# The head of the mixture of experts in a two-layer encoder kernel: picked first rows, router on unnormalised tokens, and two value blocks of the second layer computed in the first

## The chip, the cores and the metric

The kernel runs on one core of a Trainium2 chip. The metric is the device time of one execution in microseconds (us); less is better. A comparison of this kernel takes the median over a few executions.

## The reference, cut to what matters

Two layers run over 512 tokens of width 1024; a second sequence, the memory, has 256 tokens. Each layer adds a mixer, a cross-attention over the memory and a mixture of experts (MoE) to the stream, each on an RMS-normalised copy:

```
rms_norm(x, gain) = x * rsqrt(mean(x*x over the width) + 1e-6) * gain

cross-attention:  k, v = split(rms_norm(mem, norm_mem[layer]) @ wkv)      # does not depend on x
                  x += softmax(q k' / 16) v @ wo,  q = rms_norm(x, norm_xattn[layer]) @ wq
MoE:  h = rms_norm(x, norm_ffn[layer])
      group_logits = h @ w_group + b_group      (4)
      expert_logits = h @ w_expert + b_expert   (4 groups of 4)
      each token takes its best group, in it the best 2 of 4 experts, with gates
      y = sum over its 2 experts of gate * (silu(h @ w1[e]) * (h @ w3[e])) @ w2[e]
```

There are 16 experts with 256 hidden features, so 1024 rows (token and expert) are worked on in each layer. With the reference's inputs an expert gets 44 to 85 rows in the first layer and 43 to 87 in the second (counted from the reference itself).

## The kernel before, in words

Everything is float32. The stream `xT` lies feature-major (8 tiles of 128 features by 512 tokens). The large projections of the stream are done as three matmuls on a high and a low part (`project_split_pe`, L290 to L292), of a weight block of 1024 by 256 at a time; SP's queue fetches blocks in a fixed order into a ring of two (`load_blocks`), VectorE or ScalarE makes the high part of a block, and VectorE (`split_weights_dve`, L238) or GpSimd (`split_weights_pool`, L260) the low one. Each engine has one program in a fixed order and waits on semaphores; there is no planner.

**Cross-attention.** Keys and values of the memory are plain float32 projections (`project_pe`, L218 and L221). Layer 0 computes all eight blocks (4 of keys, 4 of values) ahead of its queries. Layer 1 computes six in the gaps of its mixer (`mem_ahead_pe`, L1238), and the last two value blocks after the mixer's output projection: `project_pe(pe, fx + 6, 2, memn[L], M, tokens_out=True)`. Behind them VectorE splits the first query block (L238), and the query projections start.

**Head of the MoE.** The attention's output projection has four blocks. VectorE adds each result to `xT` (L350), ScalarE squares it (L168), TensorE sums the squares over the features by a matmul with ones (`norm_pe`, L180). Then ScalarE makes `rstd` (L174, L175), VectorE writes the normalised stream `hT` in 8 tiles (L187), TensorE computes the 20 router logits feature-major in 8 matmuls (L1896), ScalarE copies them out (L1841), TensorE turns them token-major (L1900), and VectorE runs the chain of small operations that plans the experts' work (L1748 to L1802). Meanwhile TensorE turns `hT` token-major (L1906) and ScalarE copies it to `htok` (L1851).

The plan sorts the 1024 rows by expert into items of 128 rows, so many items for each expert as its rows need; two items make a turn. The first `m_plan` tells SP the experts, the second tells GpSimd each row's place. GpSimd spreads the rows to a DRAM array by 8 indirect DMAs (L2000). When all have landed SP loads the rows of items 0 and 1 (L2029) and TensorE turns them (L1943).

**The turns.** A turn is a loop body: turn the rows (L1943), the hidden layer (`hidden`, L1926), turn it (L1931), the output (`out_half`, L1936). The rows and weights of the next turn are requested by SP when an item's hidden matmuls are done (L2038, L2018), w2 when its output is done (L2023). ScalarE sends the outputs to the same DRAM array, and at the end GpSimd gathers them back (L2005).

Of the kernel before, what the change touches and what calls it, by code (L numbers as in the profile page):

```python
# [14 lines left out]
F32 = mybir.dt.float32  # L15
# [6 lines left out]
P = 128  # L22
D = 1024
T = 512
# [20 lines left out]
C_WTS = C_IOTA + ITEMS  # L45
# [15 lines left out]
B_KV1, B_COUT, B_XA1 = 51, 57, 55  # L61
# [7 lines left out]
def build(nc, wst, moe13, moe2, par_d, con_d, x_d, mem_d, out_d, rows_d, mem1_d):  # L69
    ctx = ExitStack()  # L70
    with ctx:
# [1149 lines left out]
        def mem_ahead_pe(pe, u):  # L1221
# [5 lines left out]
            if part == 0:  # L1227
                if b == 0:
                    pe.wait_ge(S("mem_in"), 48)
# [357 lines left out]
        def xattn_act(act, step, L):  # L1587
# [11 lines left out]
            def out(x):  # L1599
# [5 lines left out]
                act.sem_inc(S("x_o"), 1)  # L1605
# [6 lines left out]
        def xattn_pe(pe, L):  # L1612
# [28 lines left out]
            def out(x):  # L1641
                pe.wait_ge(S("x_pt"), XH * L + x + 1)
                if x == XH - 1:
                    pe.wait_ge(S("x_o"), XH * L + 2)
# [22 lines left out]
            pe.wait_ge(S("x_o"), XH * L + 1)  # L1667
# [3 lines left out]


# [22 lines left out]
        lgT = W[7][0:20, :]  # L1695
# [21 lines left out]
        def item_turns(eng, L):  # L1717

            def load(l):
                return eng.value_load(pairs_i[:, l:l + 1], min_val=2, max_val=ITEMS // 2)  # L1720
            return load(L), (load(0) if L else 0)
        cmp = W[6][:, 0:ITEMS * NE].rearrange("p (i e) -> p i e", e=NE)
        wts = con[:, C_WTS:C_WTS + 4]
        iota = con[:, C_IOTA:C_IOTA + ITEMS]

# [18 lines left out]

        def moe_dve(dve, step, L):
            bge = par[:, PC["bge"] + 20 * L:PC["bge"] + 20 * L + 20]
            dve.wait_ge(S("m_logits"), 3 * L + 2)
            step(nc.vector.tensor_tensor(lg, bank[4][:, 0:80].rearrange("p (t n) -> p t n", n=20),  # L1748
                                         bge.unsqueeze(1).broadcast_to([P, CH, 20]), ALU.add))
# [22 lines left out]
            dve.wait_ge(S("m_exp"), 2 * L + 2)  # L1772
# [6 lines left out]
            dve.wait_ge(S("m_logits"), 3 * L + 3)  # L1779
            cnt = bank[5][:, 64:80]  # L1780
            step(nc.vector.tensor_scalar(nblk, cnt, 0.0, None, ALU.is_gt))
            for b in range(1, CH):
                step(nc.vector.scalar_tensor_tensor(out=nblk, in0=cnt, scalar=float(P * b), in1=nblk, op0=ALU.is_gt, op1=ALU.add))
            step(nc.vector.tensor_tensor_scan(incl_b, ones[:, 0:NE], nblk, 0.0, ALU.mult, ALU.add))
            step(nc.vector.tensor_tensor(rowbase, incl_b, nblk, ALU.subtract))
            step(nc.vector.tensor_tensor(cmp, incl_b.unsqueeze(1).broadcast_to([P, ITEMS, NE]),
                                         iota.unsqueeze(2).broadcast_to([P, ITEMS, NE]), ALU.is_le))
            step(nc.vector.tensor_reduce(emapf, cmp, AX.X, ALU.add))
            step(nc.vector.tensor_scalar(emapf, emapf, float(NE - 1), None, ALU.min))
            step(nc.vector.tensor_copy(emap_i, emapf))  # L1790

            step(nc.vector.tensor_scalar(cmp[:, :, 0], iota, incl_b[:, NE - 1:NE], None, ALU.is_lt))
            step(nc.vector.tensor_reduce(pairs_f[:, 0:1], cmp[:, 0:ITEMS:2, 0], AX.X, ALU.add))
            nc.vector.tensor_copy(smalli[:, 8 + ITEMS + L:9 + ITEMS + L], pairs_f[:, 0:1]).then_inc(S("m_plan"), 1)
            step(nc.vector.tensor_scalar(rowbase, rowbase, float(P), None, ALU.mult))
            step(nc.vector.tensor_tensor(tmp64, bank[5][:, 0:64].rearrange("p (t e) -> p t e", e=NE),
                                         rowbase.unsqueeze(1).broadcast_to([P, CH, NE]), ALU.add))
# [4 lines left out]
            nc.vector.tensor_copy(rows_i, row12).then_inc(S("m_plan"), 1)  # L1802
            dve.wait_ge(S("m_plan"), 2 * L + 2)
# [3 lines left out]
            with dve.Fori(0, turns) as i:  # L1807
                for u in range(2):
                    n = 2 * i + (base + u)
                    dve.wait_ge(S("m_xt_ready"), n + 1)  # L1810
                    for half in range(2):
                        nc.vector.tensor_copy(xgT[u][:, 4 * half:4 * half + 4, :], chunks(xbank[u][half][:, :])).then_inc(
                            S(f"m_xt{half}"), 1)
                for u in range(2):
# [6 lines left out]
                for u in range(2):  # L1821
# [3 lines left out]
                    nc.vector.tensor_copy(ysb[u][:, 0, :], ybank[u][0][:, :]).then_inc(S("m_y0"), 1)  # L1825
            for t in range(CH + 1):
# [12 lines left out]
        def moe_act(act, step, L):  # L1839
            act.wait_ge(S("m_logits"), 3 * L + 1)  # L1840
            nc.scalar.activation(lgT, bank[5][0:20, :], ACT.Copy).then_inc(S("m_exp"), 1)  # L1841
            for t in range(CH):
                if t == 0:
                    act.wait_ge(S("m_routed"), 3 * L + 1)
                    step(nc.scalar.activation(sh, sh, ACT.Exp))
                if t == 2:
                    act.wait_ge(S("m_routed"), 3 * L + 2)
                    nc.scalar.activation(e2, e2, ACT.Exp).then_inc(S("m_exp"), 1)
                act.wait_ge(S("m_tok_ready"), CH * L + t + 1)
                for half in range(2):  # L1850
                    nc.scalar.activation(htok[:, t, half * T:half * T + T], bank[2 * (t % 2) + half][:, :],  # L1851
                                         ACT.Copy).then_inc(S("m_tok"), 1)
# [3 lines left out]
            act.preload_act_table_set(SILU)  # L1856
            with act.Fori(0, turns) as i:
# [4 lines left out]
                for u in range(2):  # L1862
# [5 lines left out]
                    act.wait_ge(S("m_y1"), n + 1)  # L1868
                    dst = rows_d[bass.ds(i * (2 * P) + u * P, P), :]
# [21 lines left out]

        def moe_pe(pe, L):
            wge = par[:, PC["wge"] + 160 * L:PC["wge"] + 160 * L + 160].rearrange("p (k n) -> p k n", k=DT)
            for k in range(DT):
                pe.wait_ge(S("norm_done"), DT * WHOLE[N_FFN[L]] + k + 1)
                mm = nc.tensor.matmul(bank[5][0:20, :], wge[:, k, :], hT[:, k, :], start=(k == 0), stop=(k == DT - 1))  # L1896
# [457 lines left out]
```

## Time and profile before

| | us |
|---|---|
| median of 3 executions | 1922.1 |
| lowest, highest | 1921.89, 1924.26 |
| the profiled execution's own time | 1924.91 |
| its span | 1923.0 |

| engine | busy us | share of the span |
|---|---|---|
| TensorE, matmuls (PE) | 1697.7 | 88% |
| TensorE, weight loads (PEld) | 1230.8 | 64% |
| VectorE (DVE) | 878.2 | 46% |
| ScalarE (ACT) | 501.3 | 26% |
| GpSimd (POOL) | 462.6 | 24% |

How it is read: times in the rows are microseconds from the span's start. A line such as L1926 is a line of the kernel before. A float32 matmul that is not a transpose shows as two records, a transpose as one. "PEclk" is the granted clock of TensorE as a share of its full speed. In the chain of waits, each piece is what the end of the kernel waited for at that moment.

### The profile page before, as it was taken

Reading aid. Unit: us, or ns where it says so; the run is one execution under the profiler, and the core shown is the slowest. Engines: PE = TensorE matmul, PEld = TensorE weight load, DVE = VectorE, ACT = ScalarE, POOL = GpSimd, SP = SyncE. Lnnn points to the kernel's source line nnn. Section 1 sums busy time; section 2 is a strip of 40 time slices with the busy share of each in tenths; the row PEclk is TensorE's granted clock in tenths of the full one; section 3 lists DMA queues with packets and bytes.
Section 4 is the critical chain, followed back from the end, with each engine's and each line's share of the span. In section 5 each row is a group of like instructions: output and inputs, shape, how many; then the busy total and the mean of one; then the engine's idle time right before and its main releaser. Section 6 shows DMA issues by size and latency. Waiting matters only on the chain.

```text
span 1923.0 us, 21107 instructions
## 1 busy us (share of the span) xinstructions
PE 1697.7 (88%) x7932; PEld 1230.8 (64%) x7932; DVE 878.2 (46%) x1346; ACT 501.3 (26%) x870; POOL 462.6 (24%) x288
## 2 busy tenths in 40 slices
PE   7999987699988999957999699989969999669994
PEld 4778775488856877734444588868854686334443
DVE  2878674544455115231222424789960243312223
ACT  4233235544331202210000303344540113100002
POOL 1434340243303012110000144457630031000001
PEclk9999988799989999978999799989989999879997
DMA  5222800000003332029997522211103320199984
GB/s 203 88 73 98 265 2 1 0 1 1 2 1 125 116 110 88 1 77 354 362 365 304 197 88 90 107 44 67 45 25 113 115 81 7 32 354 371 362 344 153
DMA packets 43772, 251.47 MB, mean 131 GB/s; under 512 B 4016, under 2 KB 8624, under 8 KB 26160
## 3 DMA queue, kind: packets, MB, share of 16 engines
q1 hardware_dynamic: 31392, 204.29, 29.3%
q0 software_dynamic: 7696, 29.36, 4.3%
q10 hardware_dynamic: 4608, 16.78, 2.1%
q8 instruction: 51, 0.84, 0.2%
q14 instruction: 25, 0.20, 0.0%
HBM read 207.94 MB, written 40.89 MB: 129 GB/s over the span
## 4 chain that ended last, share of the span: by engine, by line
PE 74%; DVE 13%; ACT 5%; issue 4%; DMA 3%; POOL 2%; DVEq 0%; ACTq 0%; SPq 0%; POOLq 0%
PE banks L1926 12%; PE banks L290 9%; PE banks L292 9%; PE banks L291 9%; PE banks L1936 6%; PE banks L221 4%; PE banks L374 3%; PE banks L393 3%; PE banks L218 2%; PE banks L180 2%; PE banks L1943 2%; PE banks L382 1%; DVE work L499 1%; DVE ring L1307 1%; PE banks L1625 1%
## 5 line engine op out<-in xcount | busy, mean ns | idle before, releaser
L260 POOL TENSOR_TENSOR w_lo<-ring,w_hi 128x2048 fp32r<-128x2048 f32 x46 | 216.6, 4709 | 628.2 <-DVE w_hi L248 586.4
L290 PE MATMUL banks<-x_hi,w_hi 128*128 128x512 f32 x816 | 329.6, 404 | 23.5 <-DVE x_lo L275 15.4
L291 PE MATMUL banks<-x_lo,w_hi 128*128 128x512 f32 x816 | 321.0, 393 | 0.0
L292 PE MATMUL banks<-x_hi,w_lo 128*128 128x512 f32 x816 | 320.9, 393 | 0.0
L1926 PE MATMUL banks<-ring,proj 128*128 128x512 f32 x512 | 226.7, 596 | 0.0
L290 PEld LDWEIGHTS banks<-x_hi,w_hi 128*128 128x128 f32 x816 | 155.5, 191 | 62.1 <-DVE w_lo L238 21.1
L291 PEld LDWEIGHTS banks<-x_lo,w_hi 128*128 128x128 f32 x816 | 155.5, 191 | 35.5 <-issue 3.6
L292 PEld LDWEIGHTS banks<-x_hi,w_lo 128*128 128x128 f32 x816 | 155.2, 190 | 33.2
L1926 PEld LDWEIGHTS banks<-ring,proj 128*128 128x128 f32 x512 | 95.2, 191 | 109.3 <-issue 107.2
L343 DVE TENSOR_TENSOR proj<-banks,rstd 128x512 f32<-128x512 f32 (+1 forms) x78 | 53.5, 688 | 194.5 <-PE banks L292 172.1
L1936 PE MATMUL banks<-ring,work 128*128 128x512 f32 x256 | 115.1, 592 | 0.0
L2005 POOL DMA_INDIRECT proj<-sorted_rows,smalli x16 | 15.8, 984 | 407.5 <-ACTq L1874 403.2
L350 DVE TENSOR_TENSOR xT<-xT,banks 128x512 f32<-128x512 f32 (+1 forms) x32 | 22.0, 688 | 154.4 <-PE banks L292 97.4
L1861 ACT ACTIVATE work<-banks 128x256 f32<-128x256 f32 x32 | 12.3, 384 | 283.1 <-PE banks L1926 283.1
L1943 PE MATMUL banks<-con,proj 128*128 128x128 f32 x256 | 34.3, 292 | 54.5 <-DMA proj<-sorted_rows 54.5
L1936 PEld LDWEIGHTS banks<-ring,work 128*128 128x128 f32 x256 | 47.4, 190 | 53.6 <-issue 53.6
L1817 DVE TENSOR_TENSOR work<-work,banks 128x256 f32<-128x256 f32 x32 | 13.5, 421 | 148.9 <-ACT work L1861 148.9
L430 POOL TENSOR_TENSOR ring<-ring,con 128x512 f32<-128x512 f32 x28 | 35.8, 1278 | 168.6 <-ACT ring L908 112.8
L1478 PE MATMUL banks<-work,ring 128*128 128x128 f32 x448 | 62.0, 285 | 15.3 <-DVE work L1294 9.2
L1478 PEld LDWEIGHTS banks<-work,ring 128*128 128x128 f32 x448 | 58.3, 198 | 23.4 <-issue 19.2
L1943 PEld LDWEIGHTS banks<-con,proj 128*128 128x128 f32 x256 | 31.7, 151 | 62.5 <-DMA proj<-sorted_rows 55.0
L430 POOL TENSOR_TENSOR hT<-hT,con 128x512 f32<-128x512 f32 x35 | 50.6, 1449 | 60.3 <-DVE hT L608 39.1
(409 smaller groups left out, 2857.6 us busy)
## 6 DMA issues: line engine op xcount, KB each, us to landing
ring<-in_wst SPq DMA_DIRECT2D x71, 1024.0 KB, 4.9
ring<-in_moe SPq DMA_DIRECT2D x32, 2048.0 KB, 9.7
ring<-in_moe SPq DMA_DIRECT2D x32, 1024.0 KB, 11.3
proj<-sorted_rows SPq DMA_DIRECT2D x32, 512.0 KB, 4.5
sorted_rows<-proj ACTq DMA_DIRECT2D x32, 512.0 KB, 9.2
sorted_rows<-con POOLq DMA_DIRECT2D x1, 12288.0 KB, 54.8
xT<-in_x SPq DMA_DIRECT2D x4, 512.0 KB, 8.7
out_x<-hT SPq DMA_DIRECT2D x8, 256.0 KB, 2.2
```

The costliest lines, as they stand in the source:

```text
L221: mm = nc.tensor.matmul(bk[:, 0:n], w[:, k, h * P:h * P + P], src[:, k, 0:n], start=(k == 0), stop=(k == DT - 1))
L260: nc.gpsimd.tensor_tensor(w_lo[side(b)][:, :], ring[:, b % RING, :], w_hi[side(b)][:, :], ALU.subtract).then_inc(S("w_split"), 1)
L290: nc.tensor.matmul(bk[:, :], wh[:, t, sl], x_hi[:, t, :], start=(t == 0), stop=False)
L291: nc.tensor.matmul(bk[:, :], wh[:, t, sl], x_lo[:, t, :], start=False, stop=False)
L292: mm = nc.tensor.matmul(bk[:, :], wl[:, t, sl], x_hi[:, t, :], start=False, stop=(t == DT - 1))
L374: mm = nc.tensor.matmul(bank[g][:, c * P:c * P + P], chunks(Cm)[:, c, :], chunks(Tt)[:, c, :], start=True, stop=True)
L393: mm = nc.tensor.matmul(bank[2 + g][:, c * P:c * P + P], chunks(TT)[:, c, :], chunks(X)[:, c, :], start=True, stop=True)
L430: nc.gpsimd.tensor_tensor(chunks(Cm), chunks(MT), over4(lvl[li]), ALU.mult).then_inc(S(f"inv_c{g}"), 1)
L1478: mm = nc.tensor.matmul(sbk[u % 3][:, c * P:c * P + P], chunks(k)[:, c, :], chunks(q)[:, c, :], start=True, stop=True)
L1926: mm = nc.tensor.matmul(bank[2 + u][:, :], xgT[u][:, k, :], w13[u][:, k, :], start=(k == 0), stop=(k == DT - 1))
L1936: mm = nc.tensor.matmul(ybank[u][half][:, :], hidT[u][:, a, :], w2e[u][:, a, half * T:half * T + T], start=(a == 0), stop=(a == 1))
L1943: mm = nc.tensor.transpose(xbank[u][k // 4][:, (k % 4) * P:(k % 4) * P + P], xg[u][:, k * P:k * P + P], ident)
```

## The change

1. The last two value blocks of layer 1 (`B_V1`) are computed in layer 0's MoE head: SP loads the normalised memory and the two weight blocks (3 DMAs of 1 MB) once the attention's outputs are done; `v1_pe` runs between the rank matmuls and the wait for the plan; `v1_act` copies the result and stores it to DRAM. Layer 1 loads it with one DMA of 0.5 MB and omits the two blocks. There VectorE splits the first query block ahead of the last residual of the mixer's output projection.
2. The MoE's norm: `gained_dve` writes `hF = xT * gain` tile by tile as the residuals come. `router_pe` takes, for each tile and each 128 tokens, `hF` (128x128) as stationary operand against the 20 router columns, and the squares against one column of ones, between the blocks of the output projection. The token's rstd is a column (`rcol`, 128x4) and is multiplied into the logits (VectorE) and into `htok` (ScalarE's copy).
3. The plan: item e is expert e for the first 16 items; only what an expert has beyond 128 rows goes to later items. SP loads the weights of experts 0 and 1 during the last blocks of the output projection, ahead of the plan. Rows' places are computed first, the items' experts and the number of turns after them.
4. Turn 0 is written out ahead of the loop. Its rows come not through DRAM: VectorE builds eight 0/1 tiles (`picks`), and TensorE multiplies `htok` by them (32 matmuls of 256 columns), which gives the rows of items 0 and 1 already turned. The spread to DRAM goes on beside it, for the later turns.

```diff
+        def v1_pe(pe):
+            pe.wait_ge(S("mem_in"), 80)
+            pe.wait_ge(S("norm_rstd"), N_FFN[0] + 1)
+            for b in range(2):
+                for h in range(2):
+                    for k in range(DT):
+                        mm = nc.tensor.matmul(bank[6 + b][:, h * M:h * M + M], v1_mem[:, k, h * P:h * P + P], v1_weights[b][:, k, :],
+                                              start=(k == 0), stop=(k == DT - 1))
+                mm.then_inc(S("v1_ready"), 1)
+        def v1_act(act, step):
+            for b in range(2):
+                act.wait_ge(S("v1_ready"), b + 1)
+                step(nc.scalar.activation(v1_out[:, b, :], bank[6 + b][:, :], ACT.Copy))
+            act.dma_start(v1_d, v1_out.rearrange("p a n -> p (a n)")).then_inc(S("mem_in"), 16)
...
+        def gained_dve(dve, L):
+            for t in range(DT):
+                b, half = first_xa[L] + 12 + t // 2, t % 2
+                drain(dve, b, 1, [half], lambda h, i, n, bk: nc.vector.tensor_tensor(xT[:, t, :], xT[:, t, :], bk[:, :], ALU.add))
+                dve.wait_ge(S(f"tile_free{half}"), 2 + b + 1)
+                nc.vector.tensor_scalar(hF[:, t, :], xT[:, t, :], gains("ffn", L)[:, t:t + 1], None, ALU.mult).then_inc(S("norm_done"), 1)
...
             nc.vector.tensor_copy(rows_i, row12).then_inc(S("m_plan"), 1)
+            for t in range(CH):
+                step(nc.vector.tensor_scalar(picks(chosen2, t), first_rows, row12[:, 4 + t:5 + t], None, ALU.is_equal))
+                ins = nc.vector.scalar_tensor_tensor(out=picks(chosen, t), in0=first_rows, scalar=row12[:, t:t + 1],
+                                                     in1=picks(chosen2, t), op0=ALU.is_equal, op1=ALU.add)
+            ins.then_inc(S("m_routed"), 1)
...
+        def router_pe(pe, L, tiles):
+            wge = par[:, PC["wge"] + 160 * L:PC["wge"] + 160 * L + 160].rearrange("p (k n) -> p k n", k=DT)
+            for k in tiles:
+                pe.wait_ge(S("norm_done"), DT * WHOLE[N_FFN[L]] + k + 1)
+                for t in range(CH):
+                    lg_mm = nc.tensor.matmul(bank[4][:, 20 * t:20 * t + 20], chunks(hF[:, k, :])[:, t, :], wge[:, k, :],
+                                             start=(k == 0 and t == 0), stop=(k == DT - 1), skip_group_check=True)
+                pe.wait_ge(S("norm_squared"), DT * N_FFN[L] + k + 1)
+                for t in range(CH):
+                    mm = nc.tensor.matmul(bank[7][:, t:t + 1], chunks(work[:, k, :])[:, t, :], ones[:, 0:1],
+                                          start=(k == 0 and t == 0), stop=(k == DT - 1), skip_group_check=True)
...
+            if L == 0:
+                v1_pe(pe)
             pe.wait_ge(S("m_plan"), 2 * L + 2)
...
+                def rows_picked():
+                    pe.wait_ge(S("m_routed"), 4 * (L + 1))
+                    for k in range(DT):
+                        to = xbank[k // 4][k // 2 % 2][:, (k % 2) * 2 * P:(k % 2 + 1) * 2 * P]
+                        for t in range(CH):
+                            mm = nc.tensor.matmul(to, htok[:, t, k * P:k * P + P], picks(chosen, t), start=(t == 0), stop=(t == CH - 1))
+                        if k % 4 == 3:
+                            mm.then_inc(S("m_xt_ready"), 1)
+                if opens:
+                    rows_picked()
+                else:
+                    rows_turned(0)
+                    rows_turned(1)
+                if L > 0 or not opens:
                     pe.wait_ge(S("m_y0"), n0)
                     pe.wait_ge(S("m_y1"), n0)
+                elif opens:
+                    pe.wait_ge(S("mem_in"), 96)
...
+            turn(0, True)
+            with pe.Fori(1, turns) as i:
+                turn(i, False)
...
+            o_proj = first_xa[L] + 12                      # SP's queue
+            sp.wait_ge(S("w_split"), BEFORE[o_proj + 3] + 1)
+            w13_in(0, 0)
+            sp.wait_ge(S("tile_ready1"), o_proj + 4)
+            w2_in(0, 0)
+            w13_in(1, 1)
+            w2_in(1, 1)
+            sp.wait_ge(S("m_plan"), 2 * L + 2)
...
-                project_pe(pe, fx + 6, 2, memn[L], M, tokens_out=True)
+                    project_pe(pe, fx + 6, 2, memn[0], M, tokens_out=True)       # layer 0 alone
...
-                        norm_pe(pe, N_FFN[L], T, [2 * b - 2, 2 * b - 1])
-                norm_pe(pe, N_FFN[L], T, [DT - 2, DT - 1])
+                        router_pe(pe, L, [2 * b - 2, 2 * b - 1])
+                router_pe(pe, L, [DT - 2, DT - 1])
...
-                    drain_residual(dve, B_COUT)
+                    drain_residual(dve, B_COUT, 3, 0)
+                    split_weights_dve(dve, fx + 8)
+                    drain_residual(dve, B_COUT + 3, 1, 6)
                     split_stream_dve(dve, K_XQ[1], gains("xat", 1))
```

## Rows read from the trace of the kernel before

**Rows 1.** The page: the chain that ended last, by engine.

```profile
PE 74%; DVE 13%; ACT 5%; issue 4%; DMA 3%; POOL 2%; DVEq 0%; ACTq 0%; SPq 0%; POOLq 0%
```

**Rows 2.** The chain of waits, layer 0's MoE head (start us, us, what).

```profile
826.04 3.45 PE banks L180 x8
...
863.02 9.63 DMA sorted_rows<-proj,smalli
872.66 3.19 DMA proj<-sorted_rows
875.89 3.86 PE banks L1943 x16
879.75 10.46 PE banks L1926 x24
...
902.71 10.48 PE banks L1926 x24
```

**Rows 3.** The chain of waits, layer 1's MoE head.

```profile
1649.14 3.45 PE banks L180 x8
...
1702.61 10.34 PE banks L1926 x24
```

**Rows 4.** Timeline of VectorE, layer 0's plan (start, us, engine, line, operation).

```profile
841.71 0.24 DVE L1748 TENSOR_TENSOR small<-banks,par 128x80 f32<-128x80 f32 x1 [5.36 <-PE banks L1900]
...
847.57 0.17 DVE L1770 TENSOR_TENSOR small<-small 128x16 f32<-128x16 f32 x1
...
848.75 0.17 DVE L1781 TENSOR_SCALAR small<-banks 128x16 f32<-128x16 f32 x1
...
852.38 0.22 DVE L1796 TENSOR_TENSOR small<-banks,small 128x64 f32<-128x64 f32 x1
...
853.67 0.17 DVE L1802 CAST smalli<-small 128x8 int32<-128x8 f32 x1
```

**Rows 5.** Timeline of ScalarE, the same stretch.

```profile
842.40 0.21 ACT L1845 ACTIVATE small<-small 128x16 f32<-128x16 f32 x1 [1.27 <-DVE small L1751]
...
854.64 1.28 ACT L1856 ACT_TABLE_LOAD   x1 [6.35 <-DVE smalli L1802]
```

**Rows 6.** Timeline of TensorE: matmuls of 64 columns in layer 0's mixer; transposes.

```profile
416.55 0.56 PE L949 MATMUL banks<-proj,work 128*128 128x64 f32 x4
416.94 1.11 PE L393 MATMUL banks<-ring 128*128 128x128 f32 x8
...
841.53 1.97 PE L1906 MATMUL banks<-con,hT 128*128 128x128 f32 x16
```

**Rows 7.** Groups by shape, VectorE: busy us, mean ns of one.

```profile
L1555 DVE TENSOR_SCALAR work<-work,small 128x256 f32<-128x256 f32 x32 | 9.1, 349 | 0.3
...
L2218 DVE SCALAR_TENSOR_TENSOR proj<-proj,par,rstd 128x256 f32<-128x256 f32 x8 | 3.3, 480 | 0.0
```

**Rows 8.** Layer 1's value blocks: chain; timelines of TensorE, VectorE, SP; DMA issues.

```profile
1505.63 13.83 PE banks L218 x64
...
1523.42 0.79 PE L290 MATMUL banks<-x_hi,w_hi 128*128 128x512 f32 x1 [3.98 <-DVE w_lo L238]
...
1504.42 5.39 DVE L275 SCALAR_TENSOR_TENSOR x_lo<-xT,par,x_hi 128x512 fp32r<-128x512 f32 x8 [1.38 <-ACT x_hi L269]
...
1521.08 2.29 DVE L238 TENSOR_TENSOR w_lo<-ring,w_hi 128x2048 fp32r<-128x2048 f32 x1
...
1486.94 57.10 SPq L2064 DMA_DIRECT2D ring<-in_wst  x7
...
ring<-in_wst SPq DMA_DIRECT2D x71, 1024.0 KB, 4.9
```

**Rows 9.** Windows: stretch, length, busy (x) of PE PEld DVE ACT POOL, PEclk, DMA share, GB/s.

```profile
779.00:826.04 47.04, 47.04 (x201) 37.52 (x200) 8.47 (x11) 6.70 (x11) 9.22 (x2) 1.00 0.00 0
...
1523.40:1528.60 5.20, 5.18 (x12) 4.09 (x13) 1.23 (x1) 0.00 (x0) 2.88 (x1) 0.51 0.65 227
...
902.60:925.60 23.00, 23.00 (x70) 11.21 (x69) 5.59 (x11) 1.96 (x4) 0.00 (x0) 1.00 0.93 355
```

More of the change, by code:

```diff
@@ L1719, in load, with picks @@
             def load(l):
[L1720 removed]
+                return eng.value_load(pairs_i[:, l:l + 1], min_val=NE // 2, max_val=ITEMS // 2)
             return load(L), (load(0) if L else 0)
[L1722 removed]
+        EXTRA = ITEMS - NE
+        cmp = W[6][:, 0:EXTRA * NE].rearrange("p (i e) -> p i e", e=NE)
         wts = con[:, C_WTS:C_WTS + 4]
         iota = con[:, C_IOTA:C_IOTA + ITEMS]
+        first_rows = con[:, C_ROW:C_ROW + 2 * P]
+        rcol, lnc = small[:, 952:956], small[:, 956:960]
+        more, tmp64b = small[:, 960:976], W[7][:, 0:64].rearrange("p (t e) -> p t e", e=NE)
+        chosen, chosen2 = ([W[i][:, :], W[i + 1][:, :]] for i in (8, 10))
+        def picks(buf, t):
+            return buf[t // 2][:, (t % 2) * 2 * P:(t % 2 + 1) * 2 * P]
         def back_bank(t, half):
@@ L1777, in moe_dve @@
             step(nc.vector.tensor_tensor(gate2, gate1, e2, ALU.mult))
[L1779 to L1782, printed above, removed]
+            dve.wait_ge(S("m_logits"), 2 * L + 2)
+            ranks, cnt = bank[5][:, 0:64].rearrange("p (t e) -> p t e", e=NE), bank[5][:, 64:80]
+            step(nc.vector.tensor_scalar(nblk, cnt, float(P), None, ALU.is_gt))
@@ L1788, in moe_dve @@
[L1788 to L1794, printed above, removed]
@@ L1798, in moe_dve @@
+            step(nc.vector.tensor_scalar(rowbase, iota[:, 0:NE], float(P), None, ALU.mult))
+            step(nc.vector.scalar_tensor_tensor(out=tmp64b, in0=ranks, scalar=float(P),
+                                                in1=more.unsqueeze(1).broadcast_to([P, CH, NE]), op0=ALU.is_ge, op1=ALU.mult))
+            step(nc.vector.tensor_tensor(tmp64, ranks, rowbase.unsqueeze(1).broadcast_to([P, CH, NE]), ALU.add))
+            step(nc.vector.tensor_tensor(tmp64, tmp64, tmp64b, ALU.add))
             step(nc.vector.tensor_tensor(pre, tmp64, s1, ALU.mult))
@@ L1805, in moe_dve, with rows_in @@
             base = 2 * before
-            with dve.Fori(0, turns) as i:
+            def rows_in(i):
                 for u in range(2):
@@ L1813, in moe_dve, with products @@
                             S(f"m_xt{half}"), 1)
+            def rows_picked():
+                for half in range(2):
+                    dve.wait_ge(S("m_xt_ready"), base + half + 1)
+                    for u in range(2):
+                        for j in range(2):
+                            src = xbank[half][j][:, :].rearrange("p (k u n) -> p k u n", k=2, u=2)[:, :, u, :]
+                            k = 4 * half + 2 * j
+                            ins = nc.vector.tensor_copy(xgT[u][:, k:k + 2, :], src)
+                        ins.then_inc(S(f"m_xt{half}"), 1)
+            def products(i):
                 for u in range(2):
@@ L1825, in moe_dve @@
                     nc.vector.tensor_copy(ysb[u][:, 0, :], ybank[u][0][:, :]).then_inc(S("m_y0"), 1)
+            rows_picked()
+            products(0)
+            with dve.Fori(1, turns) as i:
+                rows_in(i)
+                products(i)
             for t in range(CH + 1):
@@ L1918, in moe_pe, with turn @@
             pe.wait_ge(S("m_tok"), 2 * CH * (L + 1))
-            with pe.Fori(0, turns) as i:
+            def turn(i, opens):
                 n0, n1 = 2 * i + base, 2 * i + (base + 1)
@@ L1938, in out_half, with rows_turned @@
                     return mm
-                for u in range(2):
+                def rows_turned(u):
                     pe.wait_ge(S(f"m_x{u}"), (i + before + 1) * 16)
@@ L2082, in _ @@
             load_blocks(RING + B_XA0 + 8, 6)
+            sp.wait_ge(S("x_out"), XH)
+            sp.wait_ge(S("mem_in"), 32)
+            sp.dma_start(v1_mem, mem1_rows).then_inc(S("mem_in"), 16)
+            for b in range(2):
+                sp.dma_start(v1_weights[b], wst[(B_V1 + b) * P:(B_V1 + b + 1) * P, :].rearrange("p (k n) -> p k n", n=M)).then_inc(
+                    S("mem_in"), 16)
             moe_sync(sp, 0)
@@ L2323, in pack @@
             kv = blocks(f["xa_wkv"][L])
-            wst += [blocks(f["c_w_in"][0]), kv[:AHEAD], blocks(f["c_w_out"][0]), kv[AHEAD:]]
+            wst += [blocks(f["c_w_in"][0]), kv[:AHEAD], blocks(f["c_w_out"][0])]
+            last = kv[AHEAD:]
         else:
```

144 lines of the change are left out of this document (78 added, 66 removed).

## The prediction

> **What bounds the kernel now.** I read the chain of waits first. TensorE carries 74% of it [rows 1], so a stretch can be shortened in two ways: fewer matmuls where TensorE is busy, or less waiting where it is idle. The windows then say which of the two a stretch is. In the attention's output projection TensorE is busy for the whole 47.04 us at full clock, and VectorE for only 8.47 of them [rows 9]. The turns are the same: 23.0 of 23.0 us busy, with the DMA engines at 0.93 [rows 9]; one turn takes 902.71 - 879.75 = 22.96 us [rows 2]. The head of the MoE is a chain with an almost idle TensorE: from the last sums of squares (826.04) to the first expert matmul (879.75) pass 53.7 us in layer 0, and 1702.61 - 1649.14 = 53.5 in layer 1 [rows 2, 3]. The plan starts 15.7 us into it (841.71) and ends at 853.84 [rows 4]; the spread lands 9.63 us after its last issue at 863.02, the reload takes 3.19, the turning 3.86 [rows 2]. The third place is layer 1's value blocks: 13.83 us of matmuls, 4 us of idle TensorE behind them (the split of the first query block, which VectorE runs last), and then a cold start [rows 8, 9].
>
> I count below from the start of the last sums of squares (826.04 or 1649.14) as zero.
>
> **Router and norm.** Removed from the path: ScalarE's rstd over 512 columns, VectorE's 8 tiles, 8 router matmuls, the copy and the turning, all that lies between 3.45 and 15.7. Added: per layer 8 tiles x 4 token blocks x 2 products x 2 records = 128 records of 20 or 1 columns, each with a 128x128 load. No row has so few columns, so the load should set the pace. The nearest is the 64-column matmul: four records from 416.55 to 416.94, 0.0975 us each; above it stand the 16 transposes of 1.97 us, 0.123 each with their tail [rows 6]. I take 0.10, nearer to the first: 12.8 us, bounds 12.5 and 15.7. It replaces 16 records of 3.45 / 8 = 0.43, 6.9 us [rows 2]. All of it runs where TensorE is the bound, so it costs 5.9 us in full: the sums end at 3.45 + 5.9 = 9.35. The Trainium skill ("TensorE: Matmul & The Clock Gate", LDWEIGHTS (loading the stationary operand)) gives a load as its columns over 1.2 GHz, an estimate of 107 ns here. By it the router would take 13.7 us, 0.9 more in each layer; the 64-column row lies below that figure, so the trace does not agree with it.
>
> ScalarE's two operations on 4 columns cost 0.21 each by the 16-column row [rows 5], with hand-overs 0.55: the plan starts at 9.9 and not 15.7. VectorE's additional 8 tiles of hF (0.7 each at most) lie under the projection, where it is 18% busy [rows 9]; without that cover they would cost 5.4. TensorE turns hF at once; ScalarE's copies still end before the ranks.
>
> **The plan.** One more operation (0.27), then as before 848.75 - 841.71 = 7.04 up to the use of the ranks [rows 4]: 17.2. From there to the rows' places before took 5.1 us with 20 operations. Now there are 16; the 64-column ones take (853.67 - 852.38) / 5 = 0.26, the small ones 0.21 [rows 4]: eight by 0.21, seven by 0.26 and the last cast, 3.7, so places at 20.9 (27.8 before). Then the picks: 4 x (0.349 + 0.480) = 3.3 [rows 7], which may be 2.5 when nothing disturbs VectorE; then nine small operations, 1.9: the plan ends at 26.1. Each engine then reads the number of turns; ScalarE's table load came 0.8 after the plan [rows 4, 5], and layer 1 reads one value more (0 to 0.8, I take 0.3): 26.9 and 27.2.
>
> **Turn 0.** 32 matmuls of 256 columns are 64 records, just as many and as wide as the value blocks: 13.8 us [rows 8], in place of spread, reload and turning. VectorE's copies of the second half are needed only at the fifth expert matmul, 3.4 us on. Layer 1: TensorE has been idle since the ranks (about 17 to 27), so it starts cold. The 16 transposes after the spread took 3.86 [rows 2], where at full clock, by the 1.97 of the same 16 with their tail [rows 6], they would take some 1.8; I add that 2.1. 27.2 + 13.8 + 2.1 = 43.1, against 53.5: **10.4 us less**.
>
> **Layer 0 with the value blocks.** They start when the ranks are done, at 17.1, and take 13.8 [rows 8]: 30.9. The plan's end at 26.9 is then hidden behind them, and the picks run 30.9 to 44.7. TensorE pauses for some 2 us before the ranks (the turning is done at about 14); I add half a cold start, 1.0: 45.7 against 53.7, **8.0 us less**. Queued behind v1_pe are the picks; behind ScalarE's copies its table load, not needed before 52. The store of the result (issued at 32; landing 9.6 at worst, as the spread's [rows 2]) is there at 41.6 and the first expert matmul, which waits for it, does not feel it. The spread: places 20.9, eight issues in 8.9 (854.1 to 863.0), landing 9.6: 39.4. SP needs it only when the first item's hidden matmuls are done, past 50. The 3 MB of loads at 779 fall in a stretch without any DMA (share 0.00 [rows 9]); the experts' weights come ahead of the plan and free the spread of its neighbour.
>
> **Layer 1 without the value blocks.** TensorE ends the sums at 1505.63 and can start the queries if the split is done. Its block is requested at 1486.94, lands 4.9 later [rows 8], and VectorE needs 1.23 for the high part (its one operation in the window from 1523.4 [rows 9]) and 2.29 for the low: 1495.4, when the last block's first half comes. The low parts of the stream (from 1504.42, 0.67 per tile [rows 8]) keep pace with three matmuls of (47.04 - 3.45) / 192 = 0.227 each [rows 9] (half of the norm's 6.9, 3.45, lies inside that window). So the 1523.42 - 1505.63 = 17.8 us go, and with them the cold start: 12 matmuls in 5.2 us at clock 0.51 [rows 9], where warm ones take 2.7, 2.5 more. **20.3 us less.** The second query block is the next to be late: requested at 1502.2, where the last of the four blocks ends, high part at 1511.0 (behind the low parts of the stream, 1509.8), low part by GpSimd 4.6 later (9.22 for two [rows 9]), 1515.7, needed at 1505.6 + 48 x 0.227 = 1516.5.
>
> **Sum.** 8.0 + 10.4 + 20.3 = 38.7 us. The profiled execution took 1924.9, so it would take 1886.2; it lies 2.8 above the median, which gives **1883.4**. The turns stay 8 in each layer: no expert has over 128 rows or none.
>
> **Rivals.**
>
> *The clock falls in the router (14 in 100).* The records of 1 and 20 columns keep the array nearly unused although TensorE issues without a break. If it counts as idle, the last 64 records run at 1.2 GHz and up to 6.4 us more, and each of the two bursts in the projection is followed by a cold dozen of matmuls, 2.5 each [rows 9]. Up to 11.4 per layer; since a fall takes its time I reckon 7, 14 in all: 1897. For it: after 3.98 us without matmuls TensorE went on at clock 0.51 [rows 8, 9], so the grant follows its use. Against it: it still issues and loads all the time, and the transposes of the old head ran at their full pace (16 in 1.97 us) though the copy of the logits had left it idle before them [rows 6]. The Trainium skill ("TensorE: Matmul & The Clock Gate", What's actually happening) has the gate set by how busy the array was of late and idle as its default, which would speak for this; no row here shows loads without columns.
>
> *The value part gives its matmuls alone (10 in 100).* A late split or late low parts leave the 4.0 us of idle and the cold 2.5 where they are: 1883.4 + 6.5 = 1890. For it: the margins of 0.2 and 0.8 us above. Against: layer 0 starts its queries in the same way.
>
> *The head is shorter than I say (8 in 100).* No cold start in either layer (3.1), picks in 2.5 (0.8), records shorter than 0.0975 because a load overlaps with a column-less matmul (at 0.06, 5.1 per layer): 1883.4 - 10 = 1873 at best, 1878 for the first half of it.
>
> *Slower: the turns become bound by transfers.* The 14 turns left in the loops run with the DMA engines 0.93 busy, 21.4 of 22.96 us [rows 9, 2]. If the new phase of turn 0 let their loads collide, so that transfers took over 22.96, each us above counts 14 times; 2.8 more per turn eat the whole gain, and from there the kernel is slower, e.g. 1930 at 3.3. That needs transfers 20% slower in all turns. Against it: requests hang on the same events of the turn as before. 3 in 100. That the gains cancel within 0.2% (the least that a measurement of this kernel can tell from no change, about 4 us): 2 in 100.
>
> **How the numbers follow.** The forecast holds 63 in 100. Its own bounds: router at 0.123 instead of 0.10, 2.9 per layer; reading the values 0.8 more; cold start in full in layer 0, 1.1: 1891 above. Below: no cold start and short picks, 1879. The range takes in the second rival and most of the first, and part of the third: 1876 to 1897. Faster by over 0.2% 0.95, within it 0.02, slower 0.03.
>
> **What would show it.** First expert matmul 43 us after the end of the projection's last sums-equivalent in layer 1 and 46 in layer 0; the router's 64 last records in 6.4 us; places before the plan's end; no idle TensorE between the mixer's output projection and the queries of layer 1, with the clock at 1.00; turns of 22.96. Wrong it would be with a granted clock near 0.5 in the output projection, with the expert matmuls of layer 0 waiting for the store, or with a turn over 23.

## The result, and the profile after

The changed kernel takes 1899.9 us (median of 4, 1893.6 to 1905.6) against 1922.0 before: ratio 0.9889, interval 0.9867 to 0.9911. Taken again with more executions it is 1901.6, ratio 0.9890 (0.9872 to 0.9908). It is 22 us faster, where 38.7 were forecast; 1883.4 was forecast and the range ended at 1897. The direction and the largest term were right; the two heads and the tail were not.

Its profiled execution was the fastest of the four, 1893.63 us. In it layer 0's attention ends 5.5 us sooner than before, in code that the change does not touch; over the profiles of this study that moment moves between 772.9 and 781.0 us. So I compare stages, each from its own start. "Head" is the stretch from the end of the attention to the first expert matmul, "projection" the part of it up to the last matmul of the attention's output projection, "tail" from the last hidden-layer matmul (L1926, now L2008) to the end; "values" from the mixer's output projection in layer 1 to the first scores.

| profile | projection, layer 0 / 1 | head, layer 0 / 1 | values | tail |
|---|---|---|---|---|
| before | 47.1 / 47.1 | 100.8 / 100.5 | 45.7 | 46.2 |
| changed | 54.0 / 52.5 | 97.9 / 96.8 | 25.2 | 50.4 |
| changed, second profile | 54.1 / 57.2 | 97.9 / 101.5 | 25.2 | 50.1 |

The first two rows give -2.9, -3.7, -20.5 and +4.2, in sum 22.9 us. That this is close to the difference of the medians (22.1) is partly chance. The two profiled executions themselves lie 31.3 us apart (1924.9 and 1893.6); 5.5 of the 8.4 outside these stages lie ahead of layer 0's head and 2.9 between the two layers. The second profile gives -2.9, +1.0, -20.5 and +3.9, in sum 18.5: layer 1's head is not shorter in it at all. The turns are unchanged (174.3 from the first to the last hidden matmul, before 174.5).

The chain of waits of the changed kernel, both heads (start us, us, what); it answers to [rows 2, 3]:

```profile
832.72 1.38 PE banks L1971 x8
834.10 1.69 PE banks L1975 x8
843.61 13.91 PE banks L1685 x64
857.52 13.81 PE banks L2033 x64
871.34 10.30 PE banks L2008 x24
...
1629.41 1.69 PE banks L1975 x8
...
1647.99 2.59 issue
1650.58 16.53 PE banks L2033 x64
1667.11 10.30 PE banks L2008 x24
```

L1971 and L1975 are the router, L1685 the value blocks, L2033 the picks, L2008 the expert matmuls. A record is one row of the trace, and a float32 matmul has two. Eight router records take 0.9 us at full clock; the last sixteen take 1.38 and 1.69. Windows of the changed kernel (stretch, length, busy of PE PEld DVE ACT POOL, PEclk, DMA share, GB/s):

```profile
811.16:814.60 3.44, 3.44 (x33) 3.43 (x31) 1.17 (x2) 0.63 (x1) 0.00 (x0) 1.00 0.00 0
814.60:820.00 5.40, 5.40 (x18) 4.31 (x18) 0.00 (x0) 0.00 (x0) 0.00 (x0) 0.68 0.00 0
832.70:835.80 3.10, 3.10 (x18) 3.10 (x18) 0.00 (x0) 0.00 (x0) 0.00 (x0) 0.55 1.02 439
...
1650.50:1654.30 3.80, 3.72 (x9) 3.03 (x10) 0.00 (x0) 0.73 (x1) 1.98 (x3) 0.50 0.97 379
```

The first is a burst of 32 router records in the projection, TensorE busy all the time at 1.00. In the wide matmuls right behind it the granted clock is 0.68: 18 matmuls in 5.4 us, where 24 would fit. The third is the end of the last router burst, at 0.55, and the fourth the start of layer 1's picks behind an idle TensorE, at 0.50. Before, the projection ran at 1.00 throughout [rows 9]. And the places of the value blocks, which answer to [rows 8]:

```profile
1490.72 3.60 PE L181 MATMUL banks<-work,con 128*128 128x512 f32 x8
1493.89 0.66 PE L291 MATMUL banks<-x_hi,w_hi 128*128 128x512 f32 x1
1494.39 0.39 PE L292 MATMUL banks<-x_lo,w_hi 128*128 128x512 f32 x1
```

The queries follow the sums of squares without a pause. Before, the value blocks and an idle TensorE took 17.8 us there, and a cold start followed (matmuls at the lower of the two clocks).

### The profile page after: what moved, and what is told of

The parts are those of the page before. It is cut to its first block, busy times and chain, and to the rows that moved or that the text cites. A ratio compares the mean times of both kernels' runs of the same rounds, so it can differ in the third digit from the quotient of the medians.

```text
span 1891.7 us, 21633 instructions
## 1 busy us (share of the span) xinstructions
PE 1717.5 (91%) x8212; PEld 1272.2 (67%) x8212; DVE 882.7 (47%) x1380; ACT 500.5 (26%) x868; POOL 464.4 (25%) x288
## 4 chain that ended last, share of the span: by engine, by line
PE 77%; DVE 12%; ACT 4%; issue 4%; DMA 1%; POOL 1%; DVEq 0%; ACTq 0%; SPq 0%; POOLq 0%
PE banks L2008 12%; PE banks L291 9%; PE banks L292 9%; PE banks L293 9%; PE banks L2018 6%; PE banks L222 4%; PE banks L375 3%; PE banks L394 2%; PE banks L2033 2%; PE banks L219 1%; PE banks L383 1%; PE banks L2025 1%; PE banks L181 1%; PE banks L1479 1%; PE banks L1625 1%
## 5 line engine op out<-in xcount | busy, mean ns | idle before, releaser
L291 PE MATMUL banks<-x_hi,w_hi 128*128 128x512 f32 x816 | 328.2, 402 | 19.7 <-DVE x_lo L276 15.3
L2008 PE MATMUL banks<-ring,proj 128*128 128x512 f32 x512 | 226.4, 595 | 0.0
L2008 PEld LDWEIGHTS banks<-ring,proj 128*128 128x128 f32 x512 | 94.9, 190 | 109.3 <-issue 107.1
L2109 POOL DMA_INDIRECT proj<-sorted_rows,smalli x16 | 15.6, 977 | 405.5 <-ACTq L1947 401.2
L169 ACT ACTIVATE work<-xT 128x512 f32<-128x512 f32 x40 | 23.7, 625 | 152.2 <-DVE xT L1779 94.3
L249 DVE CAST w_hi<-ring 128x2048 fp32r<-128x2048 f32 x49 | 59.7, 1218 | 7.9 <-DMA ring<-in_wst 7.9
L222 PE MATMUL banks<-hT,ring 128*128 128x512 f32 x128 | 57.0, 605 | 2.9 <-DVE hT L1339 2.9
```

The costliest lines, as they stand in the source:

```text
L222: mm = nc.tensor.matmul(bk[:, 0:n], w[:, k, h * P:h * P + P], src[:, k, 0:n], start=(k == 0), stop=(k == DT - 1))
L249: nc.vector.tensor_copy(w_hi[side(b)][:, :], ring[:, b % RING, :]).then_inc(S("w_high"), 1)
L291: nc.tensor.matmul(bk[:, :], wh[:, t, sl], x_hi[:, t, :], start=(t == 0), stop=False)
L2008: mm = nc.tensor.matmul(bank[2 + u][:, :], xgT[u][:, k, :], w13[u][:, k, :], start=(k == 0), stop=(k == DT - 1))
```

## Experiments

Each comparison stands with its own executions of the kernel before (medians 1920.9 to 1923.2), so a difference under 2 us between medians of different comparisons says nothing by itself. "Wide" is short for the second experiment.

| kernel | median us | ratio (95%) | head 0 / 1 | tail |
|---|---|---|---|---|
| changed, again | 1901.6 | 0.9890 (0.9872 to 0.9908) | 97.9 / 101.5 | 50.1 |
| wide router | 1892.0 | 0.9837 (0.9819 to 0.9855) | 95.1 / 94.1 | 50.3 |
| interleaved router | 1896.1 | 0.9852 (0.9835 to 0.9869) | 95.7 / 94.3 | 50.2 |
| old norm and router | 1897.0 | 0.9866 (0.9849 to 0.9883) | 99.0 / 95.1 | 47.0 |
| wide, value blocks back | 1911.2 | 0.9945 (0.9924 to 0.9965) | 92.1 / 92.8 | 49.8 |
| wide, turn 0 through DRAM | 1881.2 | 0.9809 (0.9781 to 0.9837) | 90.7 / 90.9 | 46.8 |
| the same again | 1881.1 | 0.9790 (0.9767 to 0.9814) | 91.4 / 90.9 | 46.8 |
| the same, late weights | 1893.9 | 0.9858 (0.9835 to 0.9880) | 97.0 / 95.7 | 47.0 |
| changed, turn 0 through DRAM | 1891.3 | 0.9840 (0.9817 to 0.9863) | 96.0 / 98.3 | 47.2 |
| wide, early turn 0 | 1884.1 | 0.9820 (0.9796 to 0.9845) | 95.1 / 88.5 | 49.8 |
| wide, shifted code | 1888.6 | 0.9843 (0.9817 to 0.9870) | 95.1 / 93.7 | 47.3 |
| wide, mixed turn 0 | 1881.3 | 0.9787 (0.9762 to 0.9811) | 91.6 / 89.8 | 47.7 |

**The changed kernel again.** No edit.

> The changed kernel once more, for its spread and its granted clock. Theory (clock): the bursts of router records with 20 or 1 columns make TensorE's granted clock fall, and where it falls differs from execution to execution: median 1898 to 1902, spread 8 to 12 us, clock near 0.55 for 2 to 5 us behind or inside some of the bursts, behind others not. Rival (count): the router is dear only by its number of records; the clock falls have another cause, and the profile shows them at places without router bursts as well.

Measured: 1901.6, from 1900.1 to 1907.7. Windows of layer 1's projection, two of the first profile and then two of the second:

```profile
1595.40:1598.00 2.60, 2.60 (x13) 2.15 (x13) 0.00 (x0) 0.00 (x0) 2.60 (x1) 1.00 0.00 0
...
1611.50:1617.00 5.50, 5.50 (x19) 4.31 (x19) 0.00 (x0) 0.00 (x0) 0.00 (x0) 0.71 0.00 0
```

```profile
1597.00:1610.00 13.00, 13.00 (x57) 10.94 (x57) 2.67 (x4) 1.26 (x2) 4.70 (x1) 0.74 0.44 163
1610.00:1620.00 10.00, 10.00 (x54) 8.98 (x53) 1.17 (x2) 0.63 (x1) 0.00 (x0) 0.81 0.00 0
```

In the first profile one of layer 1's two bursts inside the projection has no fall behind it (projection 52.5 us), in the second both have (57.2). In these windows no fall stands in a projection away from a burst. That is where the theory put it.

**Wide router.** The same records and loads, more columns each:

```diff
+            def wge104(k):
+                o = PC["wge"] + 160 * L + 20 * k
+                return par[:, o:o + 104]
...
-                    lg_mm = nc.tensor.matmul(bank[4][:, 20 * t:20 * t + 20], chunks(hF[:, k, :])[:, t, :], wge[:, k, :],
+                    lg_mm = nc.tensor.matmul(bank[4][:, P * t:P * t + 104], chunks(hF[:, k, :])[:, t, :], wge104(k),
...
-                    mm = nc.tensor.matmul(bank[7][:, t:t + 1], chunks(work[:, k, :])[:, t, :], ones[:, 0:1],
+                    mm = nc.tensor.matmul(bank[7][:, P * t:P * t + P], chunks(work[:, k, :])[:, t, :], ones[:, 0:P],
```

> The changed kernel, with the same number of router records and weight loads, but each of more columns: 104 instead of 20 for the logits, 128 instead of 1 for the sums of squares (the added columns are not used). Theory (clock): a record's pace is set by its load (0.112 us), so the columns cost nothing, and the clock stays at 1.00 through output projection and router: 4 to 9 us faster than the changed kernel's median, 1891 to 1896, and a spread under 5 us. Rival (count): no difference within 2 us, the same falls of the clock and the same spread.

Windows of the wide router, layer 0's projection and the burst behind it:

```profile
775.60:826.30 50.70, 50.70 (x257) 43.16 (x256) 12.02 (x18) 6.72 (x11) 9.54 (x2) 1.00 0.27 104
826.30:833.40 7.10, 7.10 (x65) 7.08 (x64) 1.17 (x2) 0.63 (x1) 0.00 (x0) 1.00 0.86 323
```

It is 9.5 us faster, with the clock at 1.00 in both windows and 64 records in 7.10 us, 0.11 each. The pace is that of the narrow records at full clock, so over a hundred columns more cost nothing, and the clock does not fall. The spread did not shrink as expected (1890.0 to 1896.0, under 5 us expected). Both projections are 50.7 us: 47.1, and 3.6 for the records' number. The rival (number alone) is out. What is over 50.7 in the changed kernel, 1.8 to 6.5 us per layer, is the clock.

**Interleaved router.** One router matmul behind each three of the projection:

```diff
                         mm = nc.tensor.matmul(bk[:, :], wl[:, t, sl], x_hi[:, t, :], start=False, stop=(t == DT - 1))
+                        if between and t < DT - 1:
+                            between(DT * h + t)
...
+                                     (lambda n: router_piece(pe, L, 2 * b - 2 + n // DT, n % DT)) if b > 0 else None)
```

> The changed kernel, with one router matmul (two records) after each group of three 512-column matmuls of the output projection's blocks 1 to 3, instead of bursts of 32 records behind them; only the last two tiles' 32 records stay behind the last block (64 before). Theory (clock): no fall inside the projection, and the loads hide partly behind the wide matmuls: 8 to 14 us faster than the changed kernel's median, 1886 to 1892, spread under 6 us, one fall possible in the last 32 records. Rival (count): the records cost 0.112 us each wherever they stand; only the place changes, under 2 us faster, and the clock falls as before.

Layer 0's projection:

```profile
781.00:835.80 54.80, 54.80 (x290) 46.73 (x288) 11.72 (x19) 6.72 (x11) 9.53 (x2) 1.00 0.26 96
```

1896.1, which is 5.5 us faster than the changed kernel where 8 to 14 were expected. The clock half of the theory held: the granted clock is 1.00. The other half, that the loads hide, fell. The projection takes 54.7 us with 96 records inside it, the 32 that used to stand behind it included. Its 192 wide matmuls alone take 43.6 us (47.04 less the 3.45 of sums of squares in it before), so the records cost 11.1 us, 0.116 each. Nothing of them is hidden, as the rival had it of the records' price, and the head comes out 0.6 and 0.2 us longer than with the wide router.

**Old norm and old router**, the rest of the change kept:

```diff
-                gained_dve(dve, L)
+                drain_residual(dve, fx + 12)
+                norm_dve(dve, N_FFN[L], xT, hF, T, gains("ffn", L))
```

> The changed kernel with the old norm and the old router (sums of squares by 512-column matmuls, rstd over 512 columns, 8 tiles of normalised stream, logits feature-major, then turned); the rest of the change stays. Theory (clock): the plan starts 15.7 us after the last sums of squares begin, as before, which is where the changed kernel is too with its falls; nothing is lost: 1892 to 1898, spread under 5 us. Rival (count, as I forecast): the column router is worth 5.8 us per layer less 1.5 for 0.112 instead of 0.10, so this is 8 us slower than the changed kernel, about 1908.

1897.0, 4.6 us faster than the changed kernel, where my forecast's price of the router would have made it 8 slower. But 3.1 us of it are the tail (47.0 against 50.1), which has another cause, shown below. Its two heads take 194.1 us together, those of the changed kernel 194.7 and 199.4 in its two profiles. So the new router as it stands brings nothing; with wide columns it does, 3.9 and 1.0 us in the heads.

**Value blocks back in layer 1** (wide router): the last line stands for both layers again.

```diff
-            if L == 0:
-                v1_pe(pe)
...
+                project_pe(pe, fx + 6, 2, memn[L], M, tokens_out=True)
```

> The wide router, with the first part of the change undone: layer 1 computes its two last value blocks itself, and the first query block is split behind them, as in the kernel before. Theory (stages): layer 1 loses the 20.4 us that the traces show between the mixer's output projection and the first scores; layer 0's head gets only 1 us shorter, since the value blocks lie in its wait for the plan: 1911 to 1913 (wide router 1892). Rival: the value blocks push layer 0's first turn back by a good part of their 13.8 us, and the part's net worth is under 12 us: under 1904.

1911.2, inside the expected 1911 to 1913: layer 1's stretch is 44.9 us again instead of 25.2. Layer 0's head is 3.0 us shorter, where 1 was expected, and layer 1's 1.3. The part is worth 19 us.

**Turn 0 through DRAM** (wide router): no picks; SP loads items 0 and 1 when the spread has landed.

```diff
-            turn(0, True)
+            turn(0, False)
...
-                sp.sem_inc(S(f"m_x{u}"), 16)
+                sp.dma_start(xg[u], rows_d[u * P:(u + 1) * P, :]).then_inc(S(f"m_x{u}"), 16)
```

> The wide router, with turn 0's rows spread to DRAM, loaded and turned as in the kernel before, without the picks; the experts' weights still come early and items stay fixed. Theory (stages): from the rows' places to the first expert matmul the old way takes some 26 us and the picks some 24 to 25, so it is 1 to 3 us slower, 1893 to 1895. Rival (as I forecast for layer 1): the picks save 3.5 us and more per layer, 1899 or more. Second rival: without the weights' 2 MB beside it the spread lands so much sooner (7 instead of 9.6 us) that it is faster than the picks, 1886 to 1890.

The main theory of this run fell: it is 11 us faster than with the picks, and again when repeated. Only the second rival had it faster, and the 1881.2 lie beyond its 1886 to 1890; 3.5 us of the gain are the tail. Its chain of waits in layer 1:

```profile
1643.98 5.38 DMA sorted_rows<-proj,smalli
...
1649.37 3.19 DMA proj<-sorted_rows
...
1652.61 3.68 PE banks L2023 x16
```

Against [rows 2]: the spread lands 5.38 us after the last issue and not 9.63, with reload and turning as they were. Its route from places (1634.8) to expert matmul is 21.5 us; the picks took 24.4 in layer 1 of the changed kernel (from 1642.7), and the value blocks stood in their way in layer 0. The heads are 4.4 and 3.2 us shorter, and the tail 3.5.

**Late weights** for the first two experts, in that kernel: the first 2 MB are requested when the rows' places are ready, the rest behind the reload.

```diff
+            sp.wait_ge(S("m_plan"), 2 * L + 1)
             w13_in(0, 0)
...
-            w2_in(0, 0)
-            w13_in(1, 1)
-            w2_in(1, 1)
...
+            w13_in(1, 1)
+            w2_in(0, 0)
+            w2_in(1, 1)
```

> The wide router with turn 0's rows through DRAM, and the weights of experts 0 and 1 requested as in the kernel before: the first 2 MB with the rows' places, the rest behind the reload. Theory (neighbour): the 2 MB share the DMA engines with the spread, which again lands 9.6 us after its last issue instead of 5.4, and the first expert matmul comes 4 us later in each layer: 1889 (1881 with the early weights). Rival: the spread is sooner for another reason (its places come earlier, beside less work), and late weights cost under 1 us per layer.

Chain of waits, layer 0 and layer 1:

```profile
856.33 11.26 DMA sorted_rows<-proj,smalli
...
1655.05 10.19 DMA sorted_rows<-proj,smalli
```

It is 12.7 us slower where 8 were expected, 6.3 and 4.8 of it in the heads. The spread lands 6.5 us later than in the kernel with early weights in layer 0 (11.26 against 4.78) and 4.8 later in layer 1 (10.19 against 5.38), which is the whole of what the heads lost. So the neighbour theory holds: the 2 MB load beside the spread, not the way through DRAM, made the old head long. Which resource the two share, the run does not separate.

**The changed kernel's own router, turn 0 through DRAM.** The edit of the run through DRAM, without the wide columns.

> The changed kernel with its own router records of 20 and 1 columns, and turn 0's rows through DRAM instead of the picks. Theory (clock and picks add up): the clock falls cost what they did with the picks, 8 to 9 us, so 1889 to 1891 (changed kernel 1900 to 1902), with a spread of 7 us or more. Rival: the falls mattered only because the picks are matmuls on the path behind them; without picks most of the cost goes, under 1885.

1891.3 (1887.5 to 1896.3) against 1881.2: 10 us for the narrow records by the medians, 6.0 and 9.6 by the ratios of the two runs of the wide kernel. It adds up with the picks' price, as expected; the rival (under 1885) is out.

**Early turn 0** (wide router): TensorE reads the number of turns behind issuing the picks.

```diff
-            pe.wait_ge(S("m_plan"), 2 * L + 2)
-            turns, before = item_turns(pe, L)
...
                 if opens:
                     rows_picked()
+                    pe.wait_ge(S("m_plan"), 2 * L + 2)
+                    pe_turns.append(pe.value_load(pairs_i[:, L:L + 1], min_val=NE // 2, max_val=ITEMS // 2))
```

> The wide router, where TensorE no longer waits for the plan's end and reads the number of turns ahead of turn 0's picks, but right behind issuing them. Theory (stages): in layer 1 the picks start when their 0/1 tiles are ready, about 4.6 us sooner; in layer 0 the value blocks end later than that anyway, so nothing: 1886 to 1889, and layer 1's head from the attention's end 89.5 instead of 94.1 us. Rival: the read of the value, now between matmuls, stops the queue for its 2.6 us, and the gain is under 2 us.

Layer 1's head is 5.6 us shorter (4.6 expected), layer 0's is not, as expected. The edit saves two things in layer 1: the wait for the plan's last 2.0 us behind the 0/1 tiles, and the 2.6 us in which TensorE reads two values, for which I had taken 1.1. The picks were also 1 us shorter (15.6 us, in the wide router 16.7). The rival (a gain under 2 us) is out.

**Shifted code** (wide router): 220 additional waits that hold nobody, 110 in each layer; those of layer 1:

```diff
+            for _ in range(110 if L == 1 else 0):
+                pe.wait_ge(S("par_in"), 16)
```

> The wide router, with 220 additional waits on a semaphore long reached in TensorE's program, in two stretches where TensorE idles; they only move its code. Theory (code fetch): the 16 KB packet of the instruction queue that now comes beside the last store of the expert rows goes to another place, the store lands in 2.6 us instead of 4.7 and the tail behind the last expert matmul takes 47 to 48 us instead of 50.3: 1889 to 1891. Rival: the tail is longer for another reason (clock, HBM), and stays above 49.5.

The changed kernel's DMA traffic around its last store of expert rows, and then before's:

```profile
q8 instruction: 1, 0.02, 1.3%
...
sorted_rows<-proj ACTq DMA_DIRECT2D x1, 512.0 KB, 5.0
```

```profile
sorted_rows<-proj ACTq DMA_DIRECT2D x1, 512.0 KB, 2.6
```

In the changed kernel a packet of the instruction queue lies in this stretch (1848 to 1856 us), in before's (1883.5 to 1891.5) none. With the shifted code the store lands in 2.63 us and the tail is 47.3. The median fell by 3.5, but the ratio did not, so the effect is shown in the stage, not in the total. All profiles bear the stage out: the six with a tail of about 50 have the packet beside this store, which lands in 4.4 to 5.0 us; in the eight others (tails of 46.2 to 47.7) there is none beside it, and the store lands in 2.6. What remains, about 1 us, goes with slower back-transposes (16 in 3.78 us, before 2.61; with the shifted code 3.48).

**Mixed turn 0**: through DRAM in layer 0, early picks in layer 1. Against the kernel through DRAM, with the early read of the number of turns beside it:

```diff
-            turn(0, False)
+            turn(0, L == 1)
```

> The wide router; layer 0's turn 0 through DRAM, layer 1's with the picks, started as soon as their tiles are ready. Theory (stages): each layer takes its shorter way, from the attention's end 90.7 us in layer 0 and 88.5 in layer 1 (DRAM 90.9), so 2.4 us faster than DRAM in both (1881), if the code fetch does not come beside the last store, which is worth 2.3 to 3.5 us: 1878 to 1879, or 1881 to 1882 with it. Rival: the picks are dear in total (their code, their operations on VectorE), and only leaving them out in both layers gives the 1881: 1885 or more.

> The wide router with turn 0 through DRAM in both layers once more, beside the mixed kernel on the same chip: 1879 to 1884. Rival: its first median was low by chance, 1887 or more.

1881.3 and 1881.1: no difference. The repeat holds. By its theory the mixed kernel should have come to 1878 to 1879, since no instruction packet lies beside its last store (2.6 us); it did not. Its layer 1 head took 89.8 us and not 88.5, which is 1.1 shorter than through DRAM, and the tail is 0.9 longer. The simpler kernel, wide router and DRAM in both layers, is the one to keep: 19 us faster than the changed kernel and 40 to 41 than before.

## Why the prediction was wrong

**Value blocks, layer 1: right, with its mechanism.** Forecast 20.3, measured 20.4 (42.2 from the sums' end to the first scores, now 21.8), and confirmed by undoing.

**Router: the step that failed.** The term "12.8 us, which costs 5.9" was 14.3 by number (0.112 per record; I chose 0.10 between 0.0975 and 0.123) and then the clock's falls, which I had at nothing. The sums ended 15.3 us after my zero in layer 0 (773.44 + 47.08 = 820.52; end at 835.79) and 13.7 in layer 1, forecast 9.35; the old way started the plan at 15.7, so nearly nothing was left of the 5.8 us. That is 5.9 and 4.4 us over the forecast, 1.5 of each by number and the rest (4.4 and 2.9) by the clock; the wide router's sums end at 10.8, which is the number alone. The prediction let four 64-column records speak against the 107 ns for a load that it had as an estimate from the Trainium skill ("TensorE: Matmul & The Clock Gate", LDWEIGHTS (loading the stationary operand)); the router's own records, at 110 to 112 ns, side with that figure. The falls were my first rival, with 14 in 100 and 1897. Its mechanism is shown; I had held against it that TensorE issues and loads all the time, and it does, and the clock falls all the same. The Trainium skill ("TensorE: Matmul & The Clock Gate", What's actually happening) says that how busy the array was of late sets the gate. Whether the trace agrees hangs on what is called busy. By the profile's rows TensorE was busy for 3.44 of 3.44 us ahead of the stretch at 0.68, so by them it does not; and it was just as busy with 104 and 128 columns, where the clock stayed at 1.00.

**Plan: right.** From its start to the places it took 11.0 us (forecast 11.0), from there to its end 5.3 (5.2).

**Turn 0, layer 1.** Reading two values took 2.6 us before the first pick (forecast 1.1), the cold picks 16.5 (15.9). With the 4.4 us of the router and 0.1 of the plan that makes the 6.6 that separate 10.4 from 3.8.

**Layer 0.** The value blocks started at 23.1 (forecast 17.1), 6.0 late, 5.9 of it for the router; the half cold start, 1.0, did not come. 8.0 became 2.9. The store of the result was in time, as forecast.

**Tail.** I had nothing there; it lost 4.2 us, 2.4 of it at the last store, with the instruction packet beside it. No term or rival of the prediction had this.

**What I did not ask.** I weighed the picks against the old way as the trace showed it, 9.63 us of landing, though I had written that the early weights take its neighbour away. The same change made the old way 4.3 us shorter, so the picks replaced something that was no longer slow. This was no term of the sum (the picks' own time was right), so it is no cause of the miss, but it hid the better kernel.

| | forecast | measured |
|---|---|---|
| head, layer 0 | -8.0 | -2.9 |
| head, layer 1 | -10.4 | -3.7 |
| value blocks | -20.3 | -20.4 |
| tail | 0 | +4.2 |
| sum | -38.7 | -22.8 |

Of the 15.9 us between the sums, 10.3 are the router, 4.2 the tail and the rest the read values and the picks, less a cold start that did not come. The measured column is the first profile's; in the second, layer 1's head is 1.0 us longer than before, since the clock fell behind both bursts. One sum of the prediction is wrong without consequence: the terms of its third rival (3.1, 0.8 and twice 5.1) come to 14.1 us and not 10. Nothing of that rival came about but the missing cold start in layer 0.

## What to carry to other kernels

A TensorE that the profile shows as busy can still lose its clock: price matmuls of few columns by their loads, and count the slower clock for what follows them; additional columns that nobody reads can be free. When a change removes two things that were slow together, price each with the other already gone. And work that moves into a wait is nearly free if the wait is long enough: the value blocks' 32 matmuls cost 3 us there and saved 20.

## What the runs showed of the hardware that I had not expected

- The granted clock falls to the 1.2 GHz level for some microseconds (windows over the falls show 0.54 to 0.71) behind most bursts of 32 back-to-back records of 1 and 20 columns, and within those of 64, with TensorE's matmuls and loads both 100% busy in the trace; with 104 and 128 columns in the same time it stays at the 2.4 GHz level. The falls differ from execution to execution, and cost up to 6.5 us of a 50.7 us projection.
- A float32 record with a 128x128 load takes 0.11 us with 1, 20, 104 and 128 columns in bursts, and 0.116 us (1 and 20 columns) when two stand behind each group of three wide matmuls; there too nothing of it is hidden.
- Eight indirect stores of 512 KB land 4.8 to 5.9 us after the last issue with no weight load beside them, and 9.6 to 11.3 beside one load of 2 MB.
- A store of 512 KB lands in 4.4 to 5.0 us with one 16 KB packet of the instruction queue beside it, and in 2.6 without; 220 added waits in TensorE's program moved the packet away.
